# A merging stage of two gated mixers, done one mixer after the other, with all its products in half-size parts

**Profiler page.** The page is one execution under the profiler, slowest core; times in us unless marked ns, Lnnn a source line. Parts: engine busy times, 40 slices in busy tenths (PEclk is TensorE's granted clock), DMA queues, the critical chain, the costliest instruction groups (busy, mean ns, idle before and its releaser), DMA issues.

```text
span 2137.0 us, 24998 instructions
## 1 busy us (share of the span) xinstructions
PE 1944.4 (91%) x9418; PEld 1186.7 (56%) x9418; DVE 862.7 (40%) x1747; ACT 387.9 (18%) x672; POOL 132.9 (6%) x134
## 2 busy tenths in 40 slices
PE   7999998798868999999999999999988988889785
PEld 4655556454435888888577775666554333323232
DVE  2326626222235777777545544232244111111013
ACT  2225521110013222222211111111020000000001
POOL 0001000221210000000000000000002111101000
PEclk9999998899988999999999999999988999889898
DMA  8103205899966111211121223333329999999993
GB/s 238 51 18 113 101 11 207 308 418 418 416 273 174 50 49 49 69 54 31 40 77 59 67 68 128 79 79 79 137 110 380 424 424 426 426 427 424 425 384 129
DMA packets 174629, 418.86 MB, mean 196 GB/s; under 512 B 32935, under 2 KB 136999, under 8 KB 149964
## 3 DMA queue, kind: packets, MB, share of 16 engines
q1 hardware_dynamic: 163860, 401.24, 49.9%
q0 software_dynamic: 10560, 16.40, 2.1%
q10 hardware_dynamic: 120, 0.03, 0.0%
HBM read 411.67 MB, written 24.18 MB: 204 GB/s over the span
## 4 chain that ended last, share of the span: by engine, by line
PE 46%; issue 35%; DMA 13%; DVE 3%; SPq 2%; ACT 1%; POOL 1%; ACTq 0%; POOLq 0%; DVEq 0%
PE bank L1768 7%; PE bank L1470 6%; PE bank L1450 6%; PE bank L1451 5%; DMA stream<-in_w 5%; DMA work<-in_w 3%; PE bank L411 3%; PE bank L1714 2%; PE bank L1806 2%; PE bank L434 2%; DMA stream<-in_w_up 1%; PE bank L1709 1%; PE bank L415 1%; DMA work<-in_w_up 1%; PE bank L461 1%
## 5 line engine op out<-in xcount | busy, mean ns | idle before, releaser
L1450 PE MATMUL bank<-stream,work 128*64 128x256 f32 (+1 forms) x832 | 288.1, 504 | 51.0 <-DMA stream<-in_w 34.1
L1451 PE MATMUL bank<-stream,work 128*64 128x256 f32 (+1 forms) x832 | 288.2, 504 | 0.0
L1450 PEld LDWEIGHTS bank<-stream,work 128*64 128x64 f32 x832 | 118.6, 144 | 135.2 <-issue 64.5
L1451 PEld LDWEIGHTS bank<-stream,work 128*64 128x64 f32 x832 | 118.7, 144 | 77.3 <-issue 64.2
L1470 PE MATMUL bank<-stream,work 128*64 128x512 f32 x560 | 135.0, 612 | 2.1 <-DVE work L1641 1.8
L1641 DVE COPY work<-bank 128x128 f32<-128x128 f32 (+1 forms) x68 | 24.4, 358 | 253.6 <-PE bank L1464 252.1
L1637 DVE TENSOR_TENSOR work<-bank,work 64x256 f32<-64x256 f32 (+1 forms) x68 | 37.7, 555 | 206.3 <-ACT work L1582 205.3
L1582 ACT ACTIVATE work<-bank 64x256 f32<-64x256 f32 (+1 forms) x68 | 33.0, 485 | 474.4 <-PE bank L1451 474.3
L2138 PE MATMUL bank<-stream 128*128 128x256 f32 x480 | 114.2, 386 | 3.3 <-ACT work L2165 3.3
L1450 PE MATMUL bank<-work 128*64 128x512 f32 (+1 forms) x256 | 97.7, 536 | 18.6 <-DMA work<-in_w 18.0
L2422 PE MATMUL bank<-work,stream 128*128 128x512 f32 x256 | 112.5, 592 | 0.0
(11 more groups left out here) (435 smaller groups left out, 3190.1 us busy)
## 6 DMA issues: line engine op xcount, KB each, us to landing
stream<-in_w SPq DMA_DIRECT2D x66, 2048.0 KB, 27.5
work<-in_w SPq DMA_DIRECT2D x20, 2048.0 KB, 26.6
stream<-in_w_in SPq DMA_DIRECT2D x68, 512.0 KB, 5.2
stream<-in_w_gate SPq DMA_DIRECT2D x26, 1024.0 KB, 23.2
stream<-in_w_up SPq DMA_DIRECT2D x26, 1024.0 KB, 26.8
stream<-in_w_down SPq DMA_DIRECT2D x20, 1024.0 KB, 24.4
hT<-in_w SPq DMA_DIRECT2D x10, 2048.0 KB, 31.6
stream<-in_w_in SPq DMA_DIRECT2D x16, 1024.0 KB, 5.4
```

The costliest lines, as they stand in the source:

```text
L1450: pe.matmul(bank[2 + s][other:other + 64, 0:m.ff], tokens, m.wg[slot][:, k, :], start=k == 0, stop=k == KD - 1)
L1451: last = pe.matmul(bank[2 + s][mine:mine + 64, 0:m.ff], tokens, m.wu[slot][:, k, :], start=k == 0, stop=k == KD - 1)
```

**Old kernel.**

| what | value |
|---|---|
| time, median of 3 | 2140.87 us |
| span of the profiled execution | 2137.0 us |
| TensorE (PE) busy, whole span | 1944.4 us (91%) |
| VectorE (DVE) busy, whole span | 862.7 us (40%) |
| ScalarE (ACT) busy, whole span | 387.9 us (18%) |
| first matmuls of the merging stage | near 1311 us |
| first matmul of the output projection | 1525.69 us |

**Task.**

```python
proj = x @ w_in                                   # ga, gb: its last two groups of 1024 columns
...
o_hg = _rms_norm_heads(o_hg, hg_norm_g) * jax.nn.silu(hgate.astype(jnp.float32))
y_hg = o_hg.astype(x.dtype) @ w_branch_hg
...
o_ret = _rms_norm_heads(o_ret, ret_norm_g) * jax.nn.silu(rgate.astype(jnp.float32))
y_ret = o_ret.astype(x.dtype) @ w_branch_ret

merged = jax.nn.sigmoid(ga) * y_hg + jax.nn.sigmoid(gb) * y_ret
return merged @ w_out
```

**Change tried.** The stage runs in two phases of four steps, first all of the first mixer, then all of the second. A step makes two output tiles of one mixer: its gate and its branch are each a block product of seven half-size products (two output tiles in the place of two gates). The sums of the branch's activations are made once per phase. Those of the first phase stand in the last retention head, those of the second in the fifth step, between the gate's and the branch's additions. The first phase's result is stored, and the second phase's is added to it. The load of the output projection's weights moves from ahead of the stage into it, and the output projection's first tile waits for the last step only at its seventh slice.

```diff
-        w_mrg = stream[:, 0:8 * D].rearrange("p (s c k n) -> p s c k n", s=2, c=4, k=KD)
+        w_mrg = stream[:, 0:8 * D].rearrange("p (s c k n) -> p s c k n", s=2, c=2, k=KD)
...
+        o_part = [{(a, b): o[:, 4 * a:4 * a + 4, b * 256:b * 256 + 256] for a in range(2) for b in range(2)} for o in (oTh, oTr)]
+        o_sum = [[part[0, 1]] + [quarter(x[:, a + n * D:a + (n + 1) * D]) for n in range(3)]
+                 for part, x, a in zip(o_part, (stream, work), (12288, 0))]
+        pair_of = lambda x, a: [x[:, a + s * D:a + (s + 1) * D].rearrange("p (o n) -> p o n", o=2) for s in range(2)]
+        m_gate, m_side = (pair_of(stream, 15360), [msig[:, s] for s in range(2)]), (pair_of(stream, 17408), [mtmp[:, s] for s in range(2)])
...
+        def branch_x_sums(dve, side, own):
+
+            part, sums = o_part[side], o_sum[side]
+            for out, x, y in ((sums[2], part[1, 1], part[0, 1]), (sums[0], part[0, 1], part[0, 0]), (sums[1], part[1, 1], sums[0]),
+                              (sums[3], part[1, 0], sums[1])):
+                dve.tensor_tensor(out, x, y, ALU.subtract).then_inc(*own.up())
+                dve.wait_ge(*own.now())
+            dve.sem_inc(h_xsum[0], 1)
+
...
                 else:
-                    merge_sums(dve, 0, 0, own)
+                    gate_sums(dve, 0, own)
+                    dve.wait_ge(h_fin, G_HEADS)
+                    branch_x_sums(dve, 0, own)
...
+        GATE_BANKS, SIDE_BANKS = (4, 5, 6), (2, 3, 7)
+
...
+        def gate_sums(dve, k, own):
+            dve.wait_ge(mrg_in[k % 2], k // 2 * 32 + 32)
+            dve.wait_ge(*after(part_done, 7 * gate_t(k) - 7))
+            weight_sums(dve, merge_w(k % 2, 0), merge_w_sums(k % 2, 0), own)
+
...
         def merge_pe(pe):
-            pe.wait_ge(h_fin, G_HEADS)
-            with pe.Fori(0, KD // 2) as i:
-                for s in range(2):
-                    pe.wait_ge(mrg_in[s], i * 64 + 64)
-                    pe.wait_ge(m_ready, i * 2 + s + 1)
-                    sums = [w_mrg[:, s, 1, 0:4, :]] + m_sum[s][1:]
-                    five_products(pe, merge_w(s), sums, MRG_BANKS[s], merge_t(i * 2 + s))
-                    for c, src in ((2, oTh), (3, oTr)):
-                        if c == 3 and s == 0:
+            pe.wait_ge(r_V, R_HEADS)
+            pe.wait_ge(rr_k, R_HEADS)
+            for side in range(2):
+                with pe.Fori(0, MRG_STEPS // 4) as i:
+                    for s in range(2):
+                        k = i * 2 + (side * MRG_STEPS // 2 + s)
+                        turn = i * 32 + (side * MRG_STEPS // 4 * 32 + 32)
+                        pe.wait_ge(mrg_in[s], turn)
+                        pe.wait_ge(*after(part_added, k * 14 + 7 * RET_PAIRS - 7))
+                        five_products(pe, merge_w(s, 0), merge_w_sums(s, 0), GATE_BANKS, gate_t(k))
+                        two_products(pe, merge_w(s, 0), merge_w_sums(s, 0), GATE_BANKS, gate_t(k))
+                        if s == 0:
+                            pe.wait_ge(*after(h_xsum, side + 2))
                             pe.wait_ge(r_fin, R_HEADS + 1)
-                        if c == 3:
-                            two_products(pe, merge_w(s), sums, MRG_BANKS[s], merge_t(i * 2 + s))
-                            pe.wait_ge(*after(part_added, merge_t(i * 2 + s) * 7 + 6))
-                        for k in range(KD):
-                            last = pe.matmul(bank[4 * (1 - s) + c][:, :], w_mrg[:, s, c, k, :], src[:, k, :], start=k == 0,
-                                             stop=k == KD - 1)
-                        last.then_inc(m_done, 1)
-            pe.wait_ge(m_ready, KD + 2)
+                        pe.wait_ge(*after(part_added, k * 14 + 7 * RET_PAIRS))
+                        five_products(pe, merge_w(s, 1), merge_w_sums(s, 1), SIDE_BANKS, side_t(k), None, o_part[side], o_sum[side])
+                        two_products(pe, merge_w(s, 1), merge_w_sums(s, 1), SIDE_BANKS, side_t(k), o_part[side], o_sum[side])
             pe.wait_ge(w_o_in, 32)
 
         def merge_act(act):
-            act.wait_ge(r_fin, R_HEADS + 1)
-            with act.Fori(0, KD // 2) as i:
-                for s in range(2):
-                    t = merge_t(i * 2 + s)
-                    act.wait_ge(m_ready, i * 2 + s + 1)
-                    copy_first(act, MRG_BANKS[s], t, msig[:, s])
-                    act.wait_ge(*after(part_added, t * 7 + 6))
-                    act.activation(msig[:, s, 1, :], msig[:, s, 1, :], ACT.Sigmoid).then_inc(m_sig, 1)
-                    act.wait_ge(*after(part_added, t * 7 + 7))
-                    act.activation(msig[:, s, 0, :], msig[:, s, 0, :], ACT.Sigmoid).then_inc(m_sig, 1)
+            for k in range(MRG_STEPS):
+                gate, side = m_gate[k // 4][k % 2], m_side[k // 4][k % 2]
+                if k >= 2:
+                    act.wait_ge(m_ready, k - 1)
+                copy_first(act, GATE_BANKS, gate_t(k), gate)
+                act.wait_ge(*after(part_added, gate_t(k) * 7 + 6))
+                act.activation(gate[:, 1, :], gate[:, 1, :], ACT.Sigmoid).then_inc(m_sig, 1)
+                act.wait_ge(*after(part_added, gate_t(k) * 7 + 7))
+                act.activation(gate[:, 0, :], gate[:, 0, :], ACT.Sigmoid).then_inc(m_sig, 1)
+                copy_first(act, SIDE_BANKS, side_t(k), side)
 
         def merge_dve(dve):
-            dve.sem_inc(m_ready, 1)
-
-            def tile(i, s, own, following=True):
-                t = merge_t(i * 2 + s)
-                dve.wait_ge(m_ready, i * 2 + s + 2)
-                add_parts(dve, MRG_BANKS[s], t, msig[:, s], range(5))
-                if following:
-                    merge_sums(dve, i + s, 1 - s, own)
-                add_parts(dve, MRG_BANKS[s], t, msig[:, s], (5, 6))
-                for c in range(2):
-                    dve.wait_ge(m_done, i * 4 + 2 * s + c + 1)
-                    dve.wait_ge(m_sig, i * 4 + 2 * s + 2)
-                    dve.tensor_tensor(mtmp[:, s, c, :], bank[4 * (1 - s) + 2 + c][:, :], msig[:, s, c, :], ALU.mult).then_inc(*own.up())
-                dve.wait_ge(*own.now())
-                dve.tensor_tensor(merged[:, bass.ds(i * 2 + s, 1), :], mtmp[:, s, 0:1, :], mtmp[:, s, 1:2, :],
-                                  ALU.add).then_inc(m_ready, 1)
-
-            with dve.Fori(0, KD // 2 - 1) as i:
-                dve_own.loop(i, 10)
-                tile(i, 0, dve_own)
-                tile(i, 1, dve_own)
-            dve_own.loop_end(KD // 2 - 1)
-            tile(KD // 2 - 1, 0, dve_own)
-            tile(KD // 2 - 1, 1, dve_own, False)
+            for k in range(MRG_STEPS):
+                gate, side, to = m_gate[k // 4][k % 2], m_side[k // 4][k % 2], merged[:, k % 4 * 2:k % 4 * 2 + 2, :]
+                add_parts(dve, GATE_BANKS, gate_t(k), gate, range(5))
+                side_sums(dve, k, dve_own)
+                add_parts(dve, GATE_BANKS, gate_t(k), gate, (5, 6))
+                if k == MRG_STEPS // 2:
+                    dve.wait_ge(r_fin, R_HEADS + 1)
+                    branch_x_sums(dve, 1, dve_own)
+                add_parts(dve, SIDE_BANKS, side_t(k), side, range(5))
+                if k < MRG_STEPS - 1:
+                    gate_sums(dve, k + 1, dve_own)
+                add_parts(dve, SIDE_BANKS, side_t(k), side, (5, 6))
+                dve.wait_ge(*after(part_added, side_t(k) * 7 + 7))
+                dve.wait_ge(m_sig, 2 * k + 2)
+                if k < MRG_STEPS // 2:
+                    dve.tensor_tensor(to, gate, side, ALU.mult).then_inc(m_ready, 1)
+                else:
+                    dve.tensor_tensor(side, gate, side, ALU.mult).then_inc(*dve_own.up())
+                    dve.wait_ge(*dve_own.now())
+                    dve.tensor_tensor(to, to, side, ALU.add).then_inc(m_ready, 1)
...
+                        if n == 0 and k in (0, KD - 2):
+                            pe.wait_ge(m_ready, MRG_STEPS - 1 if k == 0 else MRG_STEPS)
...
-            sp.dma_start(w_o2, A["w_out_2"].rearrange("(k p) n -> p k n", p=P)).then_inc(w_o_in, 16)
-            with sp.Fori(0, KD // 2 - 1) as i:
-                for s in range(2):
-                    sp.wait_ge(m_done, i * 4 + 2 * s + 2)
-                    load_merge(i * 2 + s + 2, s)
-            sp.wait_ge(m_done, 2 * KD)
+            for k in range(2, MRG_STEPS):
+                sp.wait_ge(*after(part_done, 7 * side_t(k - 2) + 7))
+                if k == MRG_STEPS // 2 + 2:
+                    sp.wait_ge(m_ready, MRG_STEPS // 2)
+                    sp.dma_start(w_o2, A["w_out_2"].rearrange("(k p) n -> p k n", p=P)).then_inc(w_o_in, 16)
+                load_merge(k)
+            sp.wait_ge(*after(part_done, 7 * side_t(MRG_STEPS - 1) + 7))
```

(113 more changed lines are left out.)

**Predicted.** The matrix engine was taken to bound the merging stage; -13 - 6 - 1.5 + 9.5 = -11 us gave 2129.5 us, 8 times in 10 between 2123 and 2137, with chance 0.85 of faster by over 0.2%.

**Effect.** The edit saved 0.52% of the run time.

The changed kernel takes 2129.43 us (median of four, 2126.43 to 2131.88) against 2140.68 us of the kernel before on the same chip: ratio 0.9948, 95% interval 0.9936 to 0.996, so about 11 us less. The profiled execution took 2130.13 us.

What follows compares the result with a forecast made beforehand.

Steps and rivals of the forecast that it cites:

- the start: At the merging stage's start, the first part's copy no longer waits for the last head to be finished: about 6 us less.
- fewer columns in the branches: In the merging stage, a step becomes fourteen half-size products, 24.2 us against 25.80 us; eight steps save 13 us.
- the end: At the output projection's start, a 1.51 us wait goes because its first slices cover the last additions: 1.5 us less.
- The cost: In the fifth step, the second phase's activation sums make the matrix engine stand 6.5 us, plus 3 us of low clock.
- The first phase's sums: The first phase's activation sums fall where VectorE waits anyway; no cost was put in the sum.
- The forecast's three rows for VectorE: After the gate's fifth product: four half additions of 0.42 us, four weight sums of 0.69, four activation sums of about 1.22.
- The way in which it could have ended slower: ScalarE's branch copy, put 1 us ahead of need, comes late every step: 35 us more, 2165 us; chance of slower 0.06.
- What follows shifted whole: Behind the merging stage, what follows hangs on the router and should shift whole; no size given.

**Why the prediction was right, and what it left out at the start.**

The time came out as forecast (2129.43 us, forecast 2129.5 us), and each term of the forecast's sum held within 0.7 us. That the total agrees to 0.1 us is luck: the merging stage itself became 12.15 us shorter where the sum said 11 us, and the four executions lie between 2126.43 and 2131.88 us. For one term, the start, the forecast saw only a part of the cause.

**The main cause of the gain: fewer columns in the branches.** The stage is bound by the matrix engine, and a steady step (two output tiles of one mixer; before, one tile of both mixers, which is as much work) fell from 25.80 to 24.17 us, 13.0 us over eight, as forecast. With plain branch products put back into the new order, and the copies and additions that the half-size ones need left out, a steady step took 25.82 us and the stage 214.00 us in place of 202.41 us, about the 214.56 us of the kernel before. So the two phases, the larger loads, the start and the end together only pay for what the second phase's sums cost. Seven half-size products have 7/8 of the columns of the eight that they replace, and the engine does small ones nearly as fast per column: half-size products of eight instructions start 1.73 us apart, so one instruction of 256 tokens takes 1.73 / 8 = 0.216 us, and the old tile leaves (25.80 - 7 x 1.73) / 32 = 0.428 us for one of 512 tokens. The Trainium skill ("TensorE: Matmul & The Clock Gate", section "Wait — 56ns, not 53.3ns?") gives a warm matmul the columns over 2.4 GHz plus about 2.5 ns. If a token takes two cycles here, which no run tests, the estimate by that rule is 215.8 and 429.2 ns, and the trace agrees with it.

**The cost: 8.8 us in the fifth step, forecast 9.5 us.** The fifth step is the first of the second mixer, and the sums of that mixer's activations stand in VectorE's queue right where the matrix engine needs them. It stood idle, a stand from here on, for 6.27 us (forecast 6.5 us), and the lower clock behind the stand took 2.4 us (forecast 3 us). With these sums left out the fifth step took 24.18 us and the stage 193.58 us, 8.83 us less. The forecast's three rows for VectorE add to 4 x 0.42 + 4 x 0.69 + 4 x 1.22 = 9.3 us, which it rounded up to 10; measured from the first of these operations to the end of the last it was 9.5 us. The first phase's sums cost nothing that shows, as the forecast had it: in the last retention head VectorE's idle time in that place fell from 7.12 to 2.21 us, and the matrix engine's last wait there was 0.69 us before and after.

**The start: 6.2 us gained, forecast 6 us, with half of the cause.** The forecast put the whole gain down to one step: ScalarE's copy of the first part no longer waits for the last retention head. As to the new kernel that is right: the copy ends at 1315.30 us, and the product that needs it starts at 1318.17 us without a stand. But the wait by itself is not worth 6 us. With only the old wait put back into the changed kernel the first step took 26.17 us in place of 24.36 us, 1.8 us more, and the granted clock held at 1.00. The rest hung on something that the forecast passed over: a table load behind the wait, which went because ScalarE's part went from a loop to straight code. The groups of table loads of ScalarE in the stage, before, with count, busy time and mean ns:

```profile
L2165 ACT ACT_TABLE_LOAD x4 | 5.1, 1283 | 5.4 <-DVE work L2374 5.3
L2436 ACT ACT_TABLE_LOAD x4 | 5.1, 1283 | 0.1
```

and after, the same view (L2518 belongs to the stage behind):

```profile
L2464 ACT ACT_TABLE_LOAD x1 | 1.3, 1283 | 0.0
L2518 ACT ACT_TABLE_LOAD x1 | 1.3, 1283 | 0.0
```

The loop loaded a table ahead of the copy in each of its four turns. In the first turn that load came between the end of the last head and the copy, and made the stand of the matrix engine 3.25 us, behind which its clock fell. With only that loop written out in the kernel before, and the wait kept, the stand was 1.74 us, the clock held, and the stage took 210.24 us in place of 214.56 us: 4.3 us. With the 1.8 us of the wait that makes 6.1 of the 6.2 us. The Trainium skill ("ScalarE activation tables: per-element evaluation and per-set limits", section "Table sets in the compiler and the runtime") says that the back end places table loads per block. The eight loads in four turns and the single one in straight code agree with it, if a turn of the loop is a block of its own.

The wait taken away with the loop kept was not run, so the split between the two holds only in the order in which they were undone. An estimate from rows of the kernel before: in a later turn the load started right behind the last sigmoid, at 1363.54 us, 7.5 us ahead of its copy at 1371.03 us. In the first turn ScalarE's last operation of the head ended at 1312.68 us; a load of 1.28 us and a copy of 0.38 us behind it end near 1314.4 us, ahead of the fourth product's turn at 1314.58 + 1.73 = 1316.3 us. By that, and if the copy's place was free by then, the wait's removal alone would have brought most of the 6 us too: it took the wait and the load together to cost them.

**The end: 1.8 us gained, forecast 1.5 us.** The output projection starts with the slices that are ready, and its start shows no wait.

**The way in which it could have ended slower** was a copy of each branch that comes late behind the gate's sigmoids and a table load. There is no such load in straight code: in the fourth step the copy ended at 1400.09 us, and the product that needs it started at 1401.24 + 1.73 = 1402.97 us, 2.9 us later where the forecast gave it 1 us.

**What follows shifted whole, as far as can be seen.** The stage is 12.15 us shorter and the kernel about 11 us. In the profiled executions the part behind the stage took 612.8 us after and 611.3 us before, but 616.5 us in the kernel before with only ScalarE's loop written out, whose code behind the stage is the same; and the part ahead varies by several microseconds. So the 1 us between lies within what single executions differ by, and no run explains it.

**What to carry to other kernels.**

In a stretch that the matrix engine fills, seven half-size products for eight are worth the eighth of the columns that they save, even with their many small additions, as long as another engine's sums are ready before they are needed. Sums that fall on a change of phase cost a stand and the clock behind it, here 8.8 us against the 13.0 us that the columns gained. A loop on ScalarE that mixes a copy with another function can load tables in every turn, ahead of the copy; look for table loads between a releaser and the first instruction, since writing the loop out may take them away. When a rewrite changes a wait and a loop at once, undo them one at a time, and compare the step where they act and not only the whole stage: here the wait without the load cost 1.8 us, the load behind the wait 4.3 us more, and the whole stage would have shown 1.2 us for the wait, since another step happened to be 0.6 us shorter.

**What the runs showed of the hardware.**

The clock behind a stand: after stands of 1.73, 1.74 and 1.83 us the matrix engine went on at full speed (granted clock 1.00; sixteen instructions in 3.72 us, 24 in 5.45 us). After 3.25, 5.56 and 6.27 us it ran at the lower level for a while (granted clock 0.55 over the sixteen instructions behind the first, 0.90 over the 32 long ones behind the second, 0.60 over the sixteen behind the third), which cost 2.9, 1.5 and 2.4 us; the longest stand did not cost the most. A stand of the same length does not always cost the same either: with the old wait put back the fifth step's stand was 6.26 us, and the clock behind it cost 1.8 us in place of 2.4 us.

So one table load of 1.28 us behind a wait made a difference of 4.3 us. In the run with a sigmoid put in behind the old wait, its table load ran ahead of that wait, at 1318.77 us, 4.7 us before the sigmoid. A copy behind a sigmoid in straight code needs no load (1332.90 us, right behind two sigmoids, in that same run), which agrees with the Trainium skill ("ScalarE: Activation LUTs", section "Table sets: the hidden batching unit"), where the cheap functions stand in every set.
